# Other SBUF addresses for a group of tiles in a hybrid attention and PEER kernel

**Profile.** The page is one execution under the profiler, slowest core; times in us unless marked ns, Lnnn a source line. Parts: engine busy times, 40 slices in busy tenths (PEclk is TensorE's granted clock), DMA queues, the critical chain, the costliest instruction groups (busy, mean ns, idle before and its releaser), DMA issues.

```text
span 2016.3 us, 28693 instructions
## 1 busy us (share of the span) xinstructions
PE 1781.4 (88%) x11068; PEld 1602.0 (79%) x11068; DVE 1502.3 (75%) x1986; ACT 924.2 (46%) x1474; POOL 649.8 (32%) x553
## 2 busy tenths in 40 slices
PE   6999999999999999957775244499999999999997
PEld 6999999999999887757775244488888888888886
DVE  4464444443466547998988899988988989999997
ACT  5444444444434441223443899843443443433443
POOL 1000000001035003467777677122222224435541
PEclk9999999999999999978988556799999999999999
DMA  9566565565555969999999999588999999999994
GB/s 312 172 173 170 164 173 171 165 176 164 159 168 201 341 208 416 371 419 402 417 412 419 371 389 400 212 333 350 407 415 386 401 398 398 403 414 404 403 407 193
DMA packets 293543, 627.88 MB, mean 311 GB/s; under 512 B 10364, under 2 KB 223405, under 8 KB 234958
## 3 DMA queue, kind: packets, MB, share of 16 engines
q0 software_dynamic: 48400, 343.95, 42.1%
q1 hardware_dynamic: 244414, 281.15, 40.6%
q10 hardware_dynamic: 640, 1.63, 0.2%
HBM read 622.45 MB, written 8.44 MB: 313 GB/s over the span
## 4 chain that ended last, share of the span: by engine, by line
PE 71%; DVE 10%; issue 5%; POOL 4%; ACT 4%; DMA 3%; DVEq 3%; POOLq 0%; ACTq 0%
PE ps L2043 34%; PE ps L1689 23%; DVE u_ring L1504 5%; PE ps L1885 4%; PE ps L1871 4%; DMA u_ring<-in_peer_u,idx_all 3%; DVEq L1454 3%; POOL u_ring L704 1%; POOL u_ring L713 1%; ACT ones L1141 1%; PE ps L1810 1%; PE ps L1791 1%; PE ps L2008 1%; POOL pick L723 1%; PE ps L1800 1%
## 5 line engine op out<-in xcount | busy, mean ns | idle before, releaser
L1263 DVE TENSOR_TENSOR w_lo<-raw,w_hi 128x2048 fp32r<-128x2048 f32 x111 | 256.8, 2313 | 319.4 <-ACT w_hi L787 319.4
L1689 PE MATMUL ps<-act_hi,w_hi 128*128 128x256 f32 x1520 | 436.9, 287 | 3.5 <-DVE act_lo L1387 2.9
L1689 PE MATMUL ps<-act_lo,w_hi 128*128 128x256 f32 x1520 | 430.8, 283 | 0.0
L1689 PE MATMUL ps<-act_hi,w_lo 128*128 128x256 f32 x1520 | 430.8, 283 | 0.0
L1198 ACT ACTIVATE v_hi<-v_raw 128x2048 fp32r<-128x2048 f32 x128 | 245.7, 1919 | 389.1 <-PE ps L2043 198.2
L2043 PE MATMUL ps<-v_hi,c_hi 128*128 128x512 f32 x1024 | 398.6, 389 | 1.2 <-DVE c_lo L1583 1.2
L2043 PE MATMUL ps<-v_lo,c_hi 128*128 128x512 f32 x1024 | 398.5, 389 | 0.0
L2043 PE MATMUL ps<-v_hi,c_lo 128*128 128x512 f32 x1024 | 398.5, 389 | 0.0
L1504 DVE CUSTOM_DVE_ANT_0 u_ring<-u_ring,ps 128x2048 f32<-128x2048 f32 x144 | 326.5, 2277 | 20.4 <-DMA u_ring<-in_peer_u,idx_all 20.1
L1579 DVE TENSOR_TENSOR v_lo<-v_raw,v_hi 128x2048 fp32r<-128x2048 f32 x128 | 293.2, 2291 | 53.2 <-ACT v_hi L1198 52.6
L787 ACT ACTIVATE w_hi<-raw 128x2048 fp32r<-128x2048 f32 x112 | 214.1, 1911 | 257.3 <-PE ps L1689 210.7
(11 more groups left out here) (253 smaller groups left out, 2297.8 us busy)
## 6 DMA issues: line engine op xcount, KB each, us to landing
v_raw<-in_peer_v SPq DMA_DIRECT2D x128, 1024.0 KB, 7.4
raw<-in_w_in SPq DMA_DIRECT2D x80, 1024.0 KB
raw<-in_w_out SPq DMA_DIRECT2D x16, 1024.0 KB
wq<-in_peer_w_q SPq DMA_DIRECT2D x8, 2048.0 KB, 13.3
raw<-in_w_br_a SPq DMA_DIRECT2D x16, 512.0 KB
bias_by_query<-bias_by_distance POOLq DMA_DIRECT2D x1, 4096.0 KB, 21.0
bias_st<-bias_by_query POOLq DMA_DIRECT2D x16, 256.0 KB, 4.7
raw<-in_w_br_b SPq DMA_DIRECT2D x16, 256.0 KB
```

Source lines behind the costliest of these rows:

```text
L1263: nc.vector.tensor_tensor(w_lo[:, j % NHL], raw[:, j % NRAW], w_hi[:, j % NHL].bitcast(F32), ALU.subtract).then_inc(lo_done, 1)
L1689: last = nc.tensor.matmul(out_ap, w_parts[wp][:, slot, k], act_parts[ap][:, k], start=(k == k0 and m == 0), stop=(k == k1 - 1 and m == 2))
```

**Old kernel.**

| what | us |
|---|---|
| median of 3 runs | 2017.58 |
| lowest, highest | 2016.88, 2017.7 |
| profiled execution | 2017.58 |
| its span | 2016.3 |
| TensorE busy | 1781.4 (88%) |
| VectorE busy | 1502.3 (75%) |
| ScalarE busy | 924.2 (46%) |
| GpSimd busy | 649.8 (32%) |

**Task.**

```python
def reference(x, ...):
    h = rmsnorm(x, g_mix[l])
    ... = jnp.split(h @ w_in[l], splits, axis=-1)
    ya = swa_sink_attention(...)        # softmax with a learned sink column
    yb = moba_attention(...)
    yc = dsa_attention(...)
    merged = (jax.nn.sigmoid(ga) * (ya @ w_br_a[l]) + jax.nn.sigmoid(gb) * (yb @ w_br_b[l])
              + jax.nn.sigmoid(gc) * (yc @ w_br_c[l]))
    x = x + merged @ w_out[l]
    x = x + peer_ffn(rmsnorm(x, g_ffn[l]), peer_w_q[l], peer_sub_keys[l], peer_u[l], peer_v[l])
    return rmsnorm(x, g_final)

def peer_ffn(h, w_q, sub_keys, u_tab, v_tab):
    # 8 heads, 16 picks each out of 128 x 128 experts; u_tab, v_tab: (16384, 2048)
    ...
        a = jax.nn.gelu(jnp.einsum("td,thkd->thk", xc, u_tab[ec]))
        return jnp.einsum("thk,thkd->td", gc * a, v_tab[ec])
```

**Change tried.** Tiles get other addresses. The small tiles at 207 (sinks, statistics, row sums, `part`, `one_root`) move down by exactly 2 KiB to 205. `pickT` (1.5 KiB), `iota_f` (0.5 KiB), `c_hi[0]` and `c_lo[0]` (1 KiB each) move up by 0.46875 KiB (480 bytes) behind them, and `c_hi[1]` moves up by 64 bytes. After it `pickT`, `iota_f`, `c_hi[0]` and `c_lo[0]` begin 32 bytes past a multiple of 64 bytes, where they began at a multiple before. The highest address in use stays the same. No instruction, wait or transfer is added, removed or reordered.

```diff
-    sinkb = at("sinkb", 207, [P, A_HEADS])
-    stat = at("stat", 207.0625, [P, 7, 8])
-    smax = at("smax", 207.3125, [P, 2, 2, NT, 2])
-    rsum = at("rsum", 207.375, [P, 2, NT, 2])
-    esink = at("esink", 207.40625, [P, 2, NT, 2])
+    sinkb = at("sinkb", 205, [P, A_HEADS])
+    stat = at("stat", 205.0625, [P, 7, 8])
+    smax = at("smax", 205.3125, [P, 2, 2, NT, 2])
+    rsum = at("rsum", 205.375, [P, 2, NT, 2])
+    esink = at("esink", 205.40625, [P, 2, NT, 2])
...
-    one_root = at("one_root", 207.25, [P, 1])
-    part = at("part", 207.4375, [P, NT, NWIDE])
-    pickT = at("pickT", 205, [P, 3, P])
-    iota_f = at("iota_f", 206.5, [P, P])
+    one_root = at("one_root", 205.25, [P, 1])
+    part = at("part", 205.4375, [P, NT, NWIDE])
+    pickT = at("pickT", 205.46875, [P, 3, P])
+    iota_f = at("iota_f", 206.96875, [P, P])
...
-    c_hi = [at(f"c_hi{i}", kib, [P, NT, P], FR) for i, kib in enumerate((205, 202, 88, 89))]
-    c_lo = [at(f"c_lo{i}", kib, [P, NT, P], FR) for i, kib in enumerate((206, 204, 90, 91))]
+    c_hi = [at(f"c_hi{i}", kib, [P, NT, P], FR) for i, kib in enumerate((205.46875, 202.0625, 88, 89))]
+    c_lo = [at(f"c_lo{i}", kib, [P, NT, P], FR) for i, kib in enumerate((206.46875, 204, 90, 91))]
```

**Outcome.** The kernel now needs 0.77% more time.

The changed kernel takes 2032.91 us (median of 6 runs, 2030.22 to 2034.68) against 2017.76 us for the kernel before (6 runs, 2016.88 to 2018.79): ratio 1.0077, 95% interval 1.0066 to 1.0087. It is slower by 15.15 us, although both kernels run the same instructions in the same order. A ratio and its interval are worked out over the fast runs and can differ by up to 0.001 from the quotient of the two medians.

What follows compares the result with a forecast made beforehand. The prediction took the last stage as largest, an unbroken 695.30 us of TensorE matmuls. Its three terms were each 0 (routing at most 2 us), so the sum was 0 and the time 2017.5 us, range 2015.3 to 2020.

Steps and rivals of the forecast that it cites:

- the sum can differ from zero only through an instruction that takes longer at a new address: Whole kernel: only tile addresses change, no instruction, transfer or wait, so only slower instructions at new addresses could add time.
- TensorE in the last stage would not notice: Last stage, moved c_hi and c_lo: loads of 187 to 189 ns hide inside 227 ns matmuls; term 0.
- the readers of `pickT`, `iota_f` and the small tiles add nothing: Routing stage's 252 ScalarE operations: term 0, at most 2 us; small tiles, read by few operations: term 0.
- The stated way to the slow side: Last stage: slot 0 weight loads outlast the matmul, 23 ns on about 1150 matmuls, 26 us, 2044 us; slower 0.05.

**Why the prediction was wrong.**

The prediction was no change, 2017.5 us with a range of 2015.3 to 2020, since the change touches addresses alone. The kernel took 2032.91 us against 2017.76. The last stage, 695 us in which nothing but TensorE is on the chain, streams 128 blocks of 24 matmuls each; a block's stationary tiles lie in slot 0 or 1 in the first half and in slot 0, 1, 2 or 3 in the second. The change moved both stationary tiles of slot 0 (`c_hi[0]`, `c_lo[0]`) and one of slot 1 (`c_hi[1]`). The pitch is the distance from one matmul's start to the next.

**That the sum can differ from zero only through an instruction that takes longer at a new address: right.** The instructions and their order are the same.

**That TensorE in the last stage would not notice: wrong, and this is the failed step.** The argument ran: a weight load takes 188 ns, a matmul comes every 227 ns, so the load would have to grow by 39 ns before it shows. The load's record did not grow at all (188 ns after as before), and the pitch still rose from 226.7 to 233.2 ns in the blocks that use the moved tiles. The difference between a load's record and the pitch was no slack. (The 187 to 189 ns that the prediction read are 186 to 188 in its rows.) The trace of the kernel before could have told so: its projections, with 256 moving columns, start a matmul and a weight load every 0.12 us at a granted clock of 1.00, though each load's record is 0.19 us long.

```profile
309.99 0.28 PE L1689 MATMUL ps<-act_hi,w_hi 128*128 128x256 f32 x1
310.11 0.28 PE L1689 MATMUL ps<-act_lo,w_hi 128*128 128x256 f32 x1
...
309.99 0.19 PEld L1689 LDWEIGHTS ps<-act_lo,w_hi 128*128 128x128 f32 x1
310.11 0.19 PEld L1689 LDWEIGHTS ps<-act_hi,w_lo 128*128 128x128 f32 x1
```

The records of loads overlap each other there, so a record's length does not say how much of the stream a load takes. The 256 columns more of the last stage cost 226.7 - 120.0 = 106.7 ns, one period of the granted 2.4 GHz each in these two fp32r streams. At that price 512 columns are 213.3 ns and 256 are 106.7, and in both streams 13.3 ns a matmul are left over. That this surplus is what the weights cost is an inference; that about 6.5 ns more come with a displaced stationary tile is measured.

**The main cause.** Three stationary tiles of the last stage, `c_hi[0]`, `c_lo[0]` and `c_hi[1]`, went from multiples of 256 bytes to 224, 224 and 64 bytes past one, while the moving tiles stayed at multiples. 96 of the 128 blocks use them, and their 2304 matmuls became 6.3 ns longer on average: 14.4 us of last stage, of 15.15 us between the medians. Moving these tiles off 256-byte multiples in the kernel before (by 32, 32 and 64 bytes, with `iota_f`) gave 12.76 us of last stage and a ratio of 1.0063 (1.0046 to 1.0080). Moving `c_hi[1]` alone by 64 bytes gave 5.13 us and 1.0026 (1.0016 to 1.0036). Tiles 128 bytes past a multiple of 256 ran at 232.9 ns, and tiles 256 bytes past a multiple of 512 returned to 226.7 after three matmuls. The place of the weights is not all of it: with the stationary tiles and `v_hi`, one of the two moving tiles, displaced by the same 128 bytes, the blocks ran at 229.1 ns, and with `v_hi` displaced alone at 228.9.

**That the readers of `pickT`, `iota_f` and the small tiles add nothing: right.** With the first two moved alone, by 32 bytes, the kernel took 2017.60 us, ratio 0.9996 (0.9986 to 1.0006). The operations that read the statistics took 367 ns before and after. The small tiles were not moved alone in any run.

**The stated way to the slow side named the stage and the operand, but neither the boundary nor the size.** It spoke of longer weight loads from slot 0, 32 bytes off a 64-byte boundary, on about 1150 matmuls at 23 ns more, 26 us; the 23 ns came from no row. Measured were about 6.3 ns on twice as many: slot 1, moved by 64 bytes and left at a multiple of 64, pays as well. The loads' records stayed at 188 ns. That its total was the right order of size is partly luck, a price more than three times too high on half the matmuls. Its chance was put low because nothing in the rows showed that an address matters. But in the kernel before every stationary and moving tile of the stage lay at a multiple of 512 bytes, so its rows could not have shown it; that absence was no evidence.

**What two pages say.** The Trainium skill, "SBUF — State Buffer", section Operand start alignment, asks only that an operand start at a multiple of its element size, and says that this is about legality, not speed. The runs agree: fp32r tiles at 32, 64, 128 and 224 bytes past a multiple of 256 are legal, and they cost 4.5 to 6.6 ns a matmul. Its section Specifications (TRN2) gives 16-byte cachelines, each crossing to a new line paying a penalty. A tile moved by 32 or 64 bytes still begins at a line by that figure, and by it alone the time would not change; the measured time did.

The Trainium skill, "TensorE: Matmul & The Clock Gate", section Back-to-back issue gap, says that the spacing in a stream of weight load and matmul is set by both, pipelined. This trace agrees that both count: moving only the weights changed a spacing that the weight load's 188 ns did not fill.

**What stays open.** Why the distance from 256 bytes costs is not shown, nor the exact rule of stationary against moving tile: with `v_hi` alone displaced, two of three products read tiles at unlike places, and the blocks lost only as much as one would. The slot 1 blocks, with `c_hi[1]` always at the same 64 bytes, ran at 233.2 ns in the first half of the changed kernel, at 231.5 there with slot 0 displaced by 32 instead of 224 bytes, and at 231.1 in the second half and with `c_hi[1]` moved alone. After a block displaced by 128 bytes the pace needed three to nine matmuls to fall back. The pace depends on the blocks before in a way that no address rule here describes. The changed kernel's profiled execution also entered the last stage 2.89 us late; other kernels with nothing changed ahead of that stage did so by 4.6 and 5.4 us.

**What to carry to other kernels.**

Where a long stream of such matmuls (fp32r, 128x128 weights loaded for each, 512 columns) bounds the kernel, put stationary and moving tiles at multiples of 256 bytes; here a 64-byte step of one 1 KiB tile cost 5 us and the whole repacking 15 us in 2018. Pack the small odd-sized tiles behind the matmul operands and not ahead of them. And read the pitch from start to start: the records of loads and matmuls overlap, and a load that seemed hidden by 39 ns left no such slack.

**What the runs showed of the hardware.**

- The pitch of 128x128 by 128x512 fp32r matmuls with a weight load each is 226.67 ns at a granted clock of 1.00, and 232.9 to 233.2 ns with both stationary tiles 32, 128 or 224 bytes past a multiple of 256 and the moving tiles at multiples. It is 231.1 with one of the two stationary tiles 64 bytes past.
- The records of the weight load (188 ns) and of the engines that write the displaced tile (398 and 419 ns) don't show it.
- With both stationary tiles and the moving `v_hi` displaced by 128 bytes the slot ran at 229.1 ns instead of 232.9; the starts behind the two products that read `v_hi` came after 226.4 and 226.7 ns.
- With 256 columns the pitch is 120 ns at a granted clock of 1.00, while each weight load's record is 192 ns long. From 256 to 512 columns it grows by 106.7 ns.
- In the changed kernel the slower pace shows one matmul ahead of a displaced slot 0 (235.0 ns). Behind a slot displaced by 128 bytes it took three to nine matmuls to fall back.
- ScalarE's 128x128 operations on `iota_f` and `pickT` 32 bytes off a 64-byte multiple took 387 to 388 ns, as against 387 at multiples of 512 bytes.
